# Side work one beat later on two engines, and the operand sums on even tiles: a decoder block in float32 on one core

## The chip, the cores and the metric

The kernel runs on one core of a Trainium2 chip. A core has five engines, each with its own queue of instructions that it works off in order: TensorE (PE, matrix products and transposes, with PEld for its weight loads), VectorE (DVE), ScalarE (ACT), GpSimd (POOL) and SyncE (SP, which here only starts transfers). They meet through semaphores: an instruction waits until a counter has a value, and holds up everything behind it on its engine. Transfers run on DMA engines beside all of them. The metric is the device time in microseconds (us), the median of three runs.

## The reference, cut to what matters

One layer, 2048 tokens, width 1024. A normalised input goes through one wide projection; its parts feed three branches (a state-space scan, a windowed attention in three dilations, an attention into 256 memory rows), which are gated, merged, projected and normalised.

```python
h = rms_norm(x, norm_g)
proj = h @ w_in                      # 68 tiles of 128 channels
y = s5_ssm(u_ssm, ...)               # tables per channel group, then a scan
for g, (window, dilation) in enumerate(((128, 1), (512, 4), (2048, 16))):
    o_g, lse_g = dilated_window_attention(qh[g], kh[g], vh[g], rel_bias[g], window, dilation)
    # s = q k^T / 8 + bias; p = exp(s - max) / sum; o = p v, in blocks of 128 queries
o_attn = concat(o_g * softmax_over_groups(lse_g)) * silu(z_attn)
p_mem = softmax(q_mem @ k_mem^T / sqrt(128)); o_mem = (p_mem @ v_mem) * silu(z_mem)
gates = sigmoid(gate_logits + b_gate)
merged = gates0 * (o_ssm @ w_br_ssm) + gates1 * (o_attn @ w_br_attn) + gates2 * (o_mem @ w_br_mem)
return rms_norm(x + merged @ w_out, final_norm_g)
```

## The kernel before, in words

Every large product is made of three float32r products (high by high, low by high, high by low), lines 138 to 140, in a helper that all stages share. One such triple on a 128x128 by 128x512 piece is three matmuls. So TensorE's main work is one long row of triples, and the program writes by hand, for each engine, what is put between them.

**First stage: tiles 2 to 27.** `project(n, c, half)` makes tile n in four chunks c. A chunk may start only when the copy of the chunk three before it is out of its PSUM bank (`evac_done`, ACT's `keep_chunk`, L1464). Beside the tiles from 4 on, twelve units of tables for the scan are made, one unit in two tiles (u = 0 on tiles 4 and 5, and so on). On DVE, `table_slot(n, c)` does in the even tile cosines of the unit before (slot 0), `powers_of` (also slot 0, some 13 short instructions, the last L1964), `matrices` (slot 1, it ends with `ca`, L1947) and in slot 3 `transposable` (`ba`) and `angles`; the rest is in the odd tile. TensorE uses `ca` after the first chunk of the odd tile (L2704). ACT's table functions wait for DVE's angles, and stand in one queue with `keep_chunk`. Tiles 6 to 11 are the values: they are turned on TensorE (L2691) and copied by DVE (L2086) one tile later.

**GpSimd in this stage.** It stores the finished tiles (L1176) and makes eight sets of operands (`make_operands(q)`, L1187 to L1197): four sums of two SBUF tensors, which need not wait for one another, then four that wait in turn, all 128x512, and one transfer of seven pieces. In its loop, the instructions of loop index n follow the store of tile n-1 (of tile n-2 among the values), so they start about when TensorE starts tile n. Before, the sets stand at n = 3, 3, 13, 15, 17, 19, 21, 23. They are read when tile 27 is made.

**Second stage: 40 blocks of seven products.** Gate and SiLU tiles are made in pairs by a scheme that takes seven products instead of eight, of sums and differences of quarter matrices. A product is one step v of four triples. On DVE a step is: an addition that needs the product before it (`add_u2`, `add_u3`, `add_c21`, `add_c22`, `add_c12`, lines 2294 to 2325; two steps of seven have none), then the side slots of the step, then the low half of a weight (`factor_lo`, L2276, which waits for ACT's high half, L1475). On ACT a step is the high half and the finishing functions of that step (L1492, L1498, L1502), then the side slots. The additions and the halves come back to TensorE: `bank_ready` and the wait on `wl_done` ahead of each product.

**Side slots and beats.** A side slot comes after every 3.5 triples, by `triples_before(j)` rounded down: eight slots in seven steps, so that over a period of eight the slot stands with 1, 1, 2, 2, 3, 3, 0, 0 triples of its step still to come, and the sixth and the seventh lie in the same step. From slot 128 on, a slot is a beat. The five engines each have a `side_beat(beat)`, and hand the small steps of the two attentions on from beat to beat by lags:

```python
def step_at(beat, lag):
    k, odd = divmod(beat - lag, 5)
    t = 2 * k + (odd == 3)
    return t if odd in (0, 3) and 0 <= t < NT_B else None
```

Batch t of the 40 attention batches so begins at beat 5k (even t = 2k) or 5k+3 (odd t = 2k+1). In that beat TensorE does `turn(t-1)` (transposes of the exponentials, L2810; waits for `e_done`, all exponentials of batch t-1), `scores(t)` (L2788, L2793; waits for `s_biased`) and `output(t-2)` (L2831; waits for `t_out`), in this order: lag 5 of t-2 falls on the same beat. So batch t is turned 3 beats after its scores if t is even, 2 beats after if t is odd. In between stand, on DVE, `negate_and_min(t)` (scale, bias and row minimum of both halves, L2164 and L2167) and on ACT `exponentials(t)` (L1563; each half waits for its minimum). DVE's `keep_turned(t-1)` (two copies, L2175) frees the banks of the transposes; its first copy waits also for `o_mm`, that is for `output(t-2)`, whose input it overwrites. The last eight batches have four blocks of 128 keys, and so eight exponentials instead of four.

The memory attention follows from beat 106 on with 32 steps of two beats: scores at lag 0, transposes at lag 3 and products at lag 5 on TensorE; maximum at 0, scaling at 1 and gating at 5 on DVE; exponentials at 0 and the copy at 3 on ACT. From beat 126 on DVE also weighs the attention's output.

Of the kernel before, what the change touches and what calls it, by code (L numbers as in the profile page):

```python
# [62 lines left out]
def build_program(nc, x_t, mem_t, x_n, mem_n, norm_g, mem_norm_g, final_g, w_in, w_kv, b_gate, ssm_par, ssm_d, w_glu, b_glu,  # L63
                  w_br, w_out, rel_bias, buckets, ident_c, anti_c, sign_c, steps_c, powers_c, y_out):
    ctx = ExitStack()
    with ctx:
# [197 lines left out]
        def value_tile(n):  # L264
            return n - N_VAL if 0 <= n - N_VAL < 6 else None
# [61 lines left out]
# [5 lines that stand above are left out]
# [34 lines left out]
        def mem_at(beat, lag):  # L366

            b, odd = divmod(beat - M0 - lag, 2)
            return b if odd == 0 and 0 <= b < NT_M else None
# [339 lines left out]
        with nc.Block() as block:  # L709
# [456 lines left out]
            def _(pool):  # L1166
# [147 lines left out]
                for n in range(2, N_Z):  # L1314
                    if value_tile(n - 2) is not None:
                        store_tile(n - 2)
                    if value_tile(n - 1) is None:
                        if n == 2:
                            store_tile(0)
                        store_tile(n - 1)  # L1320
                    for q in range(8):
                        if n == (3, 3, 13, 15, 17, 19, 21, 23)[q]:
                            make_operands(q)
                sum_s1(0)
                sum_s3(0)
                sum_s2(0)
# [67 lines left out]
            def _(act):  # L1394
# [207 lines left out]
                    nc.scalar.activation(pt[:, b % 2, :], psum[5 + b % 2][:, :], ACT.Copy).then_inc(mt_out, 1)  # L1602

                def side_beat(beat):
                    t = step_at(beat, 5)
                    if t is not None:
                        keep_output(t)
                    t = step_at(beat, 0)
                    if t is not None:
                        exponentials(t)  # L1610
                    b = mem_at(beat, 3)
                    if b is not None:
                        keep_turned(b)
                    b = mem_at(beat, 0)
                    if b is not None:
                        memory_exponentials(b)
                    if beat == C_EXP:
                        act.wait_ge(cmb, 6)
                        nc.scalar.activation(fe[:, :, :], fe[:, :, :], ACT.Exp).then_inc(cmb_exp, 1)
# [202 lines left out]
            def _(dve):  # L1822
# [411 lines left out]
                    nc.vector.tensor_tensor(oa[:, i, :], oa[:, i, :], zb[:, i, :], ALU.mult).then_inc(gated, 1)  # L2234

                def side_beat(beat):
                    t = step_at(beat, 0)
                    if t is not None:
                        negate_and_min(t)
                    t = turn_at(beat)  # L2240
                    if t is not None:
                        keep_turned(t)
                    if beat == A_END + 2:
                        dve.wait_ge(st_mm, 1)
                        dve.wait_ge(o_mm, NT_B)
                        nc.vector.tensor_copy(ptr[:, :, 0:2 * P],
                                              psum[3][:, :].rearrange("p (w c) -> p w c", w=2)).then_inc(st_out, 1)
                    b = mem_at(beat, 5)
                    if b is not None:
                        gate(b)  # L2250
                    b = mem_at(beat, 0)
                    if b is not None:
                        maximum(b)
                    b = mem_at(beat, 1)
                    if b is not None:
                        normalise(b)
                    if beat == C_EXP:
                        exponents()
                    if beat == C_EXP + 2:
                        weights()  # L2260
                    w = weigh_at(beat)
                    if w is not None:
                        weigh(w)
# [918 lines left out]
```

## Time and profile before

| | |
|---|---|
| median of 3 runs | 2438.44 us (2437.22 to 2441.66) |
| the profiled execution's own time | 2437.22 us |
| its span | 2435.4 us |
| TensorE busy | 2357.9 us, 97% |
| VectorE busy | 1805.2 us, 74% |
| ScalarE busy | 789.8 us, 32% |
| GpSimd busy | 508.0 us, 21% |
| mean granted TensorE clock | 0.989 |

The profiled execution took 1.8 us more than its span, which lies around the first and last instruction. Line numbers such as L138 are lines of the kernel, and a line can be that of a helper that many stages use. In a row of the timeline the first number is the start in us from the span's start, the second the time, both for the number of instructions after "x"; a bracket at the end gives how long the engine stood idle before it and what it waited for. Matmuls overlap: each is shown with 0.39 us, but they start 0.23 us apart.

### The profile page before, as it was taken

The page shows a single profiled execution, that of the slowest core. Times are in us where ns is not written, and L with a number is a line of the kernel's source. Part 1 is how long each engine was busy: PE and PEld are TensorE (multiplying, and loading weights), DVE is VectorE, ACT ScalarE, POOL GpSimd, SP SyncE. Part 2 cuts the span into 40 slices and gives each one's busy share as a digit, 9 for nine tenths or more (in the row PEclk, how much of TensorE's full clock was granted, in tenths as well). Part 3 has the DMA queues.
Part 4 walks back from the last instruction along what each step waited for, and adds up shares of the span by engine and source line. Part 5 has one row for each costly group of instructions (what it writes and reads, how often), then busy time and mean ns, then how long its engine had stood idle before and what let it go on. Part 6 is the DMA issues. An engine that isn't in the chain of part 4 may idle for free. (4 is left out here: it accounts for less than half of the span.)

```text
span 2435.4 us, 32929 instructions
## 1 busy us (share of the span) xinstructions
PE 2357.9 (97%) x12142; PEld 1903.8 (78%) x12142; DVE 1805.2 (74%) x3072; ACT 789.8 (32%) x1633; POOL 508.0 (21%) x560
## 2 busy tenths in 40 slices
PE   9999999999989998999999998999989999999998
PEld 8888877777867776777777776888768888888887
DVE  7366778888767789866777776688665778787776
ACT  5222122212242334335555565444452111110201
POOL 0120022242023343442232222233310000000000
PEclk9999999999999999999999999999989999999999
DMA  8242344444455566643433474689754865758571
GB/s 330 100 150 80 101 127 147 135 137 143 132 177 181 168 233 217 196 162 137 147 129 134 152 284 132 184 272 280 260 183 154 287 179 175 234 182 244 159 229 62
DMA packets 194627, 433.27 MB, mean 178 GB/s; under 512 B 29343, under 2 KB 74499, under 8 KB 184996
## 3 DMA queue, kind: packets, MB, share of 16 engines
q1 hardware_dynamic: 154852, 274.89, 35.7%
q0 software_dynamic: 38576, 154.19, 18.6%
q8 instruction: 97, 1.59, 0.3%
q10 hardware_dynamic: 1040, 2.10, 0.2%
q14 instruction: 62, 0.51, 0.1%
HBM read 284.95 MB, written 146.11 MB: 177 GB/s over the span
## 5 line engine op out<-in xcount | busy, mean ns | idle before, releaser
L138 PE MATMUL bank<-h_hi,w_hi 128*128 128x512 f32 (+1 forms) x2336 | 937.1, 401 | 46.6 <-DVE w_lo L2276 20.5
L140 PE MATMUL bank<-h_hi,w_lo 128*128 128x512 f32 (+1 forms) x2336 | 913.9, 391 | 0.0
L139 PE MATMUL bank<-h_lo,w_hi 128*128 128x512 f32 (+1 forms) x2336 | 912.5, 391 | 0.0
L138 PEld LDWEIGHTS bank<-h_hi,w_hi 128*128 128x128 f32 x2336 | 442.5, 189 | 156.1 <-issue 52.2
L140 PEld LDWEIGHTS bank<-h_hi,w_lo 128*128 128x128 f32 x2336 | 441.8, 189 | 94.2
L139 PEld LDWEIGHTS bank<-h_lo,w_hi 128*128 128x128 f32 x2336 | 442.7, 190 | 88.6 <-issue 1.2
L138 PE MATMUL bank<-h_hi 128*128 128x512 f32 (+1 forms) x688 | 266.1, 387 | 6.1 <-ACT keep L1502 2.1
L140 PE MATMUL bank<-h_hi,h_lo 128*128 128x512 f32 (+1 forms) x688 | 258.7, 376 | 0.0
L139 PE MATMUL bank<-h_lo,h_hi 128*128 128x512 f32 (+1 forms) x688 | 258.5, 376 | 0.0
L138 PEld LDWEIGHTS bank<-h_hi 128*128 128x128 f32 x688 | 130.0, 189 | 36.1 <-issue 11.4
L2276 DVE TENSOR_TENSOR w_lo<-w_raw,w_hi 128x512 fp32r<-128x512 f32 x159 | 121.7, 766 | 48.2 <-ACT w_hi L1475 48.2
L1475 ACT ACTIVATE w_hi<-w_raw 128x512 fp32r<-128x512 f32 x159 | 99.6, 627 | 160.2 <-PE bank L140 124.1
L139 PEld LDWEIGHTS bank<-h_lo,h_hi 128*128 128x128 f32 x688 | 130.1, 189 | 24.0 <-issue 1.4
L140 PEld LDWEIGHTS bank<-h_hi,h_lo 128*128 128x128 f32 x688 | 130.0, 189 | 23.8
L1464 ACT ACTIVATE ev<-bank 128x512 f32<-128x512 f32 x112 | 64.3, 592 | 209.1 <-PE bank L140 206.2
L1794 ACT ACTIVATE h_hi<-tb 128x512 fp32r<-128x512 f32 x32 | 20.2, 632 | 342.5 <-DVE tb L2501 342.5
L130 DVE CAST w_hi<-w_raw 128x1024 fp32r<-128x1024 f32 (+1 forms) x81 | 56.0, 692 | 78.6 <-PE bank L140 59.7
L1207 POOL TENSOR_TENSOR keep<-w_raw 128x512 f32<-128x512 f32 x40 | 57.9, 1448 | 252.1 <-DMA w_raw<-w_in 208.8
L1563 ACT ACTIVATE tsc<-tsc,stat 128x256 f32<-128x256 f32 (+1 forms) x192 | 88.4, 464 | 62.4 <-DVE stat L2167 62.4
L1362 POOL DMA_DIRECT2D gt<-proj_d x32 | 24.5, 766 | 390.6 <-DVE tb L2501 386.7
L2164 DVE SCALAR_TENSOR_TENSOR tsc<-bank,bias 128x512 f32<-128x512 f32 x80 | 54.7, 684 | 64.0 <-PE bank L2788 56.2
L132 DVE TENSOR_TENSOR w_lo<-w_raw,w_hi 128x1024 fp32r<-128x1024 f32 (+1 forms) x81 | 98.6, 1218 | 2.8
(302 smaller groups left out, 3167.7 us busy)
## 6 DMA issues: line engine op xcount, KB each, us to landing
w_raw<-w_in SPq DMA_DIRECT2D x160, 256.0 KB, 4.1
gt<-proj_d POOLq DMA_DIRECT2D x32, 768.0 KB, 7.8
proj_d<-ev POOLq DMA_DIRECT2D x22, 1024.0 KB, 4.9
proj_d<-ev POOLq DMA_DIRECT2D x81, 256.0 KB, 4.1
proj_d<-keep POOLq DMA_DIRECT2D x79, 256.0 KB, 3.7
lo_raw<-hx_d SPq DMA_DIRECT2D x18, 1024.0 KB, 7.9
w_raw<-w_br SPq DMA_DIRECT2D x32, 512.0 KB, 4.3
wx_raw<-w_br SPq DMA_DIRECT2D x32, 512.0 KB, 4.3
```

The lines of the kernel that those rows point to most:

```text
L130: nc.vector.tensor_copy(hi, raw[:, s, 0:kt, :]).then_inc(w_hi_done, 1)
L132: nc.vector.tensor_tensor(lo, raw[:, s, 0:kt, :], hi.bitcast(F32), ALU.subtract).then_inc(w_split[s], 1)
L138: nc.tensor.matmul(out, ah, bh, start=(start and n == 0), stop=False, skip_group_check=onto)
L139: nc.tensor.matmul(out, ah, bl, start=False, stop=False, skip_group_check=onto)
L140: last = nc.tensor.matmul(out, al, bh, start=False, stop=(stop and n == len(pairs) - 1), skip_group_check=onto)
L1207: nc.gpsimd.tensor_tensor(w_s1, w_a21, w_a22, ALU.add).then_inc(ws_done[0], 1)
L1362: pool.dma_start(gt[:, u % 2, :, :], src[n][:, :, chunk_cols(q)]).then_inc(gt_loaded[u % 2], 16)
L1464: nc.scalar.activation(dst, src, ACT.Copy).then_inc(evac_done, 1)
L1475: nc.scalar.activation(factor(b, i)[0], FACTOR_RAW[i], ACT.Copy).then_inc(wh_done[0], 1)
L1563: nc.scalar.activation(e, e, ACT.Exp, bias=stat[:, 0, at:at + 1], scale=-1.0, accum_out=stat[:, 1, at:at + 1]).then_inc(e_done, 1)
L2164: nc.vector.scalar_tensor_tensor(out, sc, -SCALE, bi, ALU.mult, ALU.add).then_inc(s_biased, 1)
L2276: nc.vector.tensor_tensor(lo, FACTOR_RAW[i], hi.bitcast(F32), ALU.subtract).then_inc(wl_done[0], 1)
```

## The change

Two things are edited, and both move instructions; none is added or removed.

The eight `make_operands` calls of GpSimd go to n = 6, 8, 10, 12, 14, 16, 18 and 20: all on even tiles.

In the second stage, each piece of side work on ACT and DVE comes one beat later than before: on ACT `keep_output` (5 to 6), `exponentials` (0 to 1), the memory's `keep_turned` (3 to 4) and `memory_exponentials` (0 to 1); on DVE `negate_and_min` (0 to 1), the attention's `keep_turned` (one beat later, and now ahead of `negate_and_min`), `gate` (5 to 6), `maximum` (0 to 1) and `normalise` (1 to 2). TensorE's, GpSimd's and SyncE's beats stay.

```diff
@@ GpSimd, the loop over the tiles of the first stage
-                    for q in range(8):
-                        if n == (3, 3, 13, 15, 17, 19, 21, 23)[q]:
-                            make_operands(q)
+                    q, odd = divmod(n - 6, 2)
+                    if 0 <= q < 8 and odd == 0:
+                        make_operands(q)
@@ ScalarE, side_beat
-                    t = step_at(beat, 5)
+                    t = step_at(beat, 6)
                     if t is not None:
                         keep_output(t)
-                    t = step_at(beat, 0)
+                    t = step_at(beat, 1)
                     if t is not None:
                         exponentials(t)
-                    b = mem_at(beat, 3)
+                    b = mem_at(beat, 4)
                     if b is not None:
                         keep_turned(b)
-                    b = mem_at(beat, 0)
+                    b = mem_at(beat, 1)
                     if b is not None:
                         memory_exponentials(b)
@@ VectorE, side_beat
-                    t = step_at(beat, 0)
+                    t = turn_at(beat - 1)
+                    if t is not None:
+                        keep_turned(t)
+                    t = step_at(beat, 1)
                     if t is not None:
                         negate_and_min(t)
-                    t = turn_at(beat)
-                    if t is not None:
-                        keep_turned(t)
...
-                    b = mem_at(beat, 5)
+                    b = mem_at(beat, 6)
                     if b is not None:
                         gate(b)
-                    b = mem_at(beat, 0)
+                    b = mem_at(beat, 1)
                     if b is not None:
                         maximum(b)
-                    b = mem_at(beat, 1)
+                    b = mem_at(beat, 2)
                     if b is not None:
                         normalise(b)
```

VectorE before, around `negate_and_min` of batch 13 (the four rows L2164 and L2167); L2294 and L2325 are `add_u2` and `add_c12`, L2276 is `factor_lo`, `s_mm` counts TensorE's scores, `t_mm` its transposes, `o_mm` its outputs, `mm_done` its products, `scaled` DVE's own additions:

```order
L2294 TENSOR_TENSOR ev<-bank,keep 128x512 [waits c12_stored1,evac_done,mm_done]
L2164 SCALAR_TENSOR_TENSOR tsc<-bank,bias 128x512 [waits t_mm,s_mm]
L2167 TENSOR_REDUCE stat<-tsc 128x2 [waits s_biased]
L2164 SCALAR_TENSOR_TENSOR tsc<-bank,bias 128x512
L2167 TENSOR_REDUCE stat<-tsc 128x2 [waits s_biased]
L2175 COPY ptr<-bank 128x8x64 [waits t_mm,o_mm]
L2175 COPY ptr<-bank 128x8x64 [waits t_mm]
L2276 TENSOR_TENSOR w_lo<-keep,w_hi 128x512 [waits root_done]
L2325 TENSOR_TENSOR ev<-bank,ev 128x512 [waits scaled,mm_done]
```

The same place after the change:

```order
L2294 TENSOR_TENSOR ev<-bank,keep 128x512 [waits c12_stored1,evac_done,mm_done]
L2276 TENSOR_TENSOR w_lo<-keep,w_hi 128x512 [waits root_done]
L2325 TENSOR_TENSOR ev<-bank,ev 128x512 [waits scaled,mm_done]
L2175 COPY ptr<-bank 128x8x64 [waits t_mm,o_mm]
L2175 COPY ptr<-bank 128x8x64 [waits t_mm]
L2164 SCALAR_TENSOR_TENSOR tsc<-bank,bias 128x512 [waits t_mm,s_mm]
L2167 TENSOR_REDUCE stat<-tsc 128x2 [waits s_biased]
L2164 SCALAR_TENSOR_TENSOR tsc<-bank,bias 128x512
L2167 TENSOR_REDUCE stat<-tsc 128x2 [waits s_biased]
```

A `factor_lo` and the addition of the next step, with its wait for the product of this one, have come ahead of the two copies, and the copies ahead of the minimum.

GpSimd before, from the fourth store of a tile on (L1176 with `proj_d` is a plain tile, with `v_d` a tile of values):

```order
L1176 DMA proj_d<-ev 128x2048 x3
L1176 DMA v_d<-ev 128x2048 x6
L1176 DMA proj_d<-ev 128x2048
L1187 TENSOR_TENSOR hx<-h_hi,h_lo 128x512 x4
L1190 TENSOR_TENSOR hx<-hx 128x512
L1192 TENSOR_TENSOR hx<-hx 128x512
L1193 TENSOR_TENSOR hx<-hx 128x512
L1195 TENSOR_TENSOR hx<-hx 128x512
L1197 DMA hx_d<-hx 128x7x512
```

GpSimd after the change, from the first store of a values tile on:

```order
L1176 DMA v_d<-ev 128x2048
L1187 TENSOR_TENSOR hx<-h_hi,h_lo 128x512 x4
L1190 TENSOR_TENSOR hx<-hx 128x512
L1192 TENSOR_TENSOR hx<-hx 128x512
L1193 TENSOR_TENSOR hx<-hx 128x512
L1195 TENSOR_TENSOR hx<-hx 128x512
L1197 DMA hx_d<-hx 128x7x512
L1176 DMA v_d<-ev 128x2048 x2
```

A set of sums now stands behind every second store, among the values too, where there was none. TensorE's row is the same instruction by instruction.

## Rows read from the trace of the kernel before

**Rows 1.** The page: the span, and engines' busy time.

```profile
span 2435.4 us, 32929 instructions
...
PE 2357.9 (97%) x12142; PEld 1903.8 (78%) x12142; DVE 1805.2 (74%) x3072; ACT 789.8 (32%) x1633; POOL 508.0 (21%) x560
```

**Rows 2.** Waits of PE, 350 to 600 us: what for, total, times, longest.

```profile
PE bank L138 <- ACT ev L1464: 6.7, 6, 1.7
PE bank L2704 <- DVE ca L1947: 5.2, 3, 1.7
```

**Rows 3.** Timeline of PE: the last of those three waits for `ca`.

```profile
590.96 0.41 PE L2704 MATMUL bank<-ca,bb 128*16 128x128 f32 x8 [1.73 <-DVE ca L1947]
```

**Rows 4.** Timeline of POOL and DVE at operand set 4, tile 17.

```profile
442.08 5.03 POOL L1187 TENSOR_TENSOR hx<-h_hi,h_lo 128x512 f32<-128x512 f32 x4
...
452.29 1.29 POOL L1195 TENSOR_TENSOR hx<-hx 128x512 f32<-128x512 f32 x1
...
441.83 5.84 DVE L1925 TENSOR_TENSOR ba<-pw_ar,bb 128x512 f32<-128x512 f32 x1
```

**Rows 5.** Timeline of DVE: a short instruction beside operand set 1.

```profile
138.53 1.30 DVE L1925 TENSOR_TENSOR sm_th<-par,sm_dt 128x4 f32<-128x4 f32 x1
```

**Rows 6.** Timeline of POOL, DVE, PE at tiles 26 and 27, no set beside.

```profile
655.54 0.53 POOL L1176 DMA_DIRECT2D proj_d<-ev  x1 [22.29 <-ACT ev L1464]
...
656.62 0.68 DVE L1925 TENSOR_TENSOR cs<-cs 128x512 f32<-128x512 f32 x1
...
660.35 0.23 DVE L1964 TENSOR_TENSOR pw_t<-sm_ldt,powers 128x68 f32<-128x68 f32 x1
...
673.49 0.76 DVE L1947 TENSOR_TENSOR ca<-ca,tmp 128x576 f32<-128x576 f32 x1
...
681.74 0.41 PE L2704 MATMUL bank<-ca,bb 128*16 128x128 f32 x8
```

**Rows 7.** Timeline of DVE and PE at tiles 10 and 11, among the values.

```profile
296.91 0.76 DVE L1947 TENSOR_TENSOR ca<-ca,tmp 128x576 f32<-128x576 f32 x1
...
303.08 0.41 PE L2704 MATMUL bank<-ca,bb 128*16 128x128 f32 x8
```

**Rows 8.** Timeline of PE, then DVE, then ACT, batch 13.

```profile
1236.70 0.88 PE L2788 MATMUL bank<-ka,qa 64*64 64x192 f32 x16
1237.51 1.09 PE L2831 MATMUL bank<-ptr,va 128*64 128x128 f32 x16
...
1239.10 0.40 PE L140 MATMUL bank<-h_hi,h_lo 128*128 128x512 f32 x1
...
1243.53 0.71 PE L2810 MATMUL bank<-ident,tsc 64*128 64x64 f32 x16
...
1237.64 0.69 DVE L2164 SCALAR_TENSOR_TENSOR tsc<-bank,bias 128x512 f32<-128x512 f32 x1 [2.83 <-PE bank L2788]
...
1240.29 1.28 DVE L2175 COPY ptr<-bank 128x512 f32<-128x512 f32 x2
...
1242.08 0.68 DVE L2325 TENSOR_TENSOR ev<-bank,ev 128x512 f32<-128x512 f32 x1
...
1241.32 0.19 ACT L1563 ACTIVATION_READ_ACCUMULATOR tsc<-tsc,stat 128x1 f32 x1
```

**Rows 9.** Waits of PE, 1124 to 1400 us, batches 0 to 31.

```profile
PE bank L138 <- DVE w_lo L2276: 3.2, 4, 1.0
```

**Rows 10.** Timeline of ACT: first and last exponential of batch 32's eight.

```profile
1402.66 0.40 ACT L1563 ACTIVATE tsc<-tsc,stat 128x128 f32<-128x128 f32 x1 [3.44 <-DVE stat L2167]
...
1405.38 0.39 ACT L1563 ACTIVATE tsc<-tsc,stat 128x128 f32<-128x128 f32 x1
```

**Rows 11.** Windows: length; busy PE, PEld, DVE, ACT, POOL; PE clock; DMA share; GB/s.

```profile
1454.00:1466.00 12.00, 9.89 (x72) 7.93 (x72) 9.38 (x13) 9.32 (x29) 1.09 (x2) 0.86 0.85 332
1467.00:1479.00 12.00, 8.59 (x72) 6.66 (x72) 11.93 (x15) 9.98 (x26) 4.73 (x4) 1.00 0.25 89
1503.00:1725.00 222.00, 221.87 (x1036) 184.69 (x1036) 172.02 (x336) 103.08 (x254) 73.84 (x91) 0.99 0.76 235
```

## The prediction

> **What bounds the kernel.** I read the page first: TensorE is busy 2357.9 of 2435.4 us [rows 1], so 77 us is all that shorter waits could give, and any edit counts only as far as TensorE waits longer or less, or its clock falls. The reader should then take the waits of TensorE stage by stage. In the stage of tables it waits 6.7 us for ACT's `keep_chunk` and 5.2 us for `ca` [rows 2]; beside the attention batches 0 to 31 it waits for a weight's low half, 3.2 us [rows 9]; in the memory stage it is busy 221.87 of 222 us [rows 11]. No attention row stands among those waits: all of what the change delays is now in time, and the question is by how much. That is read from the timeline around one batch [rows 8], and the price of a clock that falls from windows behind a wait [rows 11].
>
> **Attention batches: the delay.** Let T be the end of a batch's scores, 1236.70 + 0.88 = 1237.58 in rows 8. The output that follows ends at 1238.60, T+1.02. The next batch is turned at 1243.53, T+5.95, with seven triples between, so a triple takes (1243.53 − 1238.60)/7 = 0.70 us. The slot of rows 8 has one triple of its step left, whose last matmul ends at 1239.10 + 0.40, T+1.92; with r triples left a product ends at T + 1.22 + 0.70r.
>
> Before, the minimum starts at once, at 1237.64, and the last accumulator read of the exponentials ends at 1241.32 + 0.19 = 1241.51: 3.87 us from one to the other, and 2.0 us ahead of the turn. After the change DVE reaches the minimum of an odd batch only behind the side slot's step boundary: it must first do the next step's addition, which waits for the product (0.06 + 0.6 us), then the two copies (1.28 in rows 8 where nothing holds them; I take 1.2). So
>
> minimum starts at X = T + 1.22 + 0.70r + 0.06 + 0.6 + 1.2, exponentials end at X + 3.87, turn is due at T + 5.95.
>
> The eight positions of a slot have r = 1, 1, 2, 2, 3, 3, 0, 0, and odd batches visit each once in eight. With an addition behind the slot: r = 1 (two positions) X = T+3.8, wait 1.7 each; r = 2 (one) 2.4; r = 3 (one) 3.1. Four positions have no wait for a product between: in one the two slots share a step, two have r = 0 with the product done already, and one step has no addition. There the copies still wait for the output at T+1.02, so X = T+2.3 and the wait is 0.2, three times; for the r = 2 position without addition I take 0.55, because ACT does that product's high half and finishing ahead of the exponentials (no row has it alone: between 0.2 as its neighbours, and 2.4 as with an addition). Sum: 3.4 + 2.4 + 3.1 + 0.6 + 0.55 = 10.05 us for eight odd batches, **20.1** for the sixteen of the first 32.
>
> The last eight batches have eight exponentials: 1402.66 to 1405.77 [rows 10], 3.1 us, which makes X+3.87 into X+4.6. Their four odd batches fall on positions worth 2.4, 1.7, 0.2 and 0.55: with 0.75 more each, and one more 0.3 for ACT's queue, 8.2. Even batches are turned one beat later, at T+8.0 to T+8.7, so only the r = 2 and r = 3 positions miss, by 0.35: 1.5 in all. New waits: 20.1 + 8.2 + 1.5 = **+29.8 us**. Bounds: 0, if the addition is no real stop there (below), and 20 odd batches × 3.1 = 62, if all wait like the worst.
>
> **The clock.** The window behind the 2.1 us wait at 1454 has a granted clock of 0.86: 0.14 × 12 = 1.7 us lost. The window behind a 3.0 us wait has 1.00 [rows 11]. So a wait sometimes costs a drop and sometimes not. Six of the new waits are 2.4 us or longer (I give each 0.8 of a drop), five are about 1.7 (0.3 each): 6.3 × 1.7 = **+10.7**. Bounds: 0, and all eleven, 18.7.
>
> **What goes in that stage.** The low half stands behind fewer side ops on DVE now (a `factor_lo` has come ahead of copies and minimum in the order), so I take all four waits of rows 9 as gone: **−3.2** (between 0 and −3.2).
>
> **Operand sets.** A set is 11.5 us of GpSimd (442.08 to 453.58 [rows 4]). Its four unwaited sums hold one DVE operation for their whole 5.03 us: the one of 5.84 us, which is 0.68 to 0.76 for the same size when alone [rows 4, 6]; after that small DVE operations take about one GpSimd sum each (1.30 against 0.23 [rows 5, 6]). The sets at odd tiles 13 to 23 meet the even tile's leftovers and angles, which explains the 5.2 us behind `ca` and, through ACT's table functions in one queue with `keep_chunk`, the 6.7 [rows 2, 3]. I give each of those three waits one drop at the 1.7 of rows 11, 5.1, so that the stage now costs 11.9 + 5.1 = 17.0.
>
> At even tiles the set begins with the store, 655.54 + 0.53 in the pattern of tile 26, and runs to 667.6. DVE starts cosines there (656.62), then powers until 660.58, then matrices until 674.25; TensorE needs `ca` at 681.74: 7.5 us to spare [rows 6], among the values 303.08 − 297.67 = 5.4 [rows 7]. During the set DVE gets one operation through in the first 5 us, then one or two small ones per sum of 1.3 us: at 667.6 it stands where it stood undisturbed at 658.9, so it is 8.7 us late (6 to 11 by how many small ones slip between). Four plain tiles: 8.7 − 7.5 = 1.3 each with rounding, 5.2; the first set, at n = 6, about 0.8; the three among the values, whose short tiles carry less DVE work beside, about 0.3 each. Sum 6.9, and 2 for the clock: 8.9 instead of 17.0, **−8.1**. Bounds: 6 us late leaves nothing, −17; 11 us late gives 4 × 3.5 + 2.9 + 3 × 3.1 = 26 and up to seven drops of 1.7, 38 instead of 17, +21. The sets that stood at n = 3 gained nothing: no table unit runs there.
>
> By the Trainium skill, "SBUF — State Buffer", section "Who interferes with whom", the pair of ports that VectorE and GpSimd share is held for one whole instruction, and the one that issues first blocks the other. Rows 4 differ: one DVE operation of 5.84 us lies across four sums. If engines took turns sum by sum instead, the eight sums would let eight DVE operations through (some 4 us of them), DVE would be 11.5 − 4 = 7.5 us late, just its slack, and this term would be −17 and the time 2459. I give that 0.15, inside the forecast's own range.
>
> **Memory attention and the rest: 0.** The same one beat goes from its slack, but its lags are three and two beats of two, and 221.87 of 222 us busy [rows 11] says nothing there is close. If that cover is gone it is the chain maximum, normalise, exponentials, 32 times; I keep 0 to +6 for it. TensorE's, GpSimd's and SyncE's beats do not move, so no transfer starts elsewhere than before.
>
> **Sum.** 29.8 + 10.7 − 3.2 − 8.1 = +29.2 on 2437.2, the profiled execution's time: 2466.4. The median of the runs is 1.2 above the profiled one, 2467.6: **2468 us**.
>
> **Rivals.**
> 1. *The delay is hidden and the tables gain: faster.* Place: DVE's queue behind the side slot. If the additions do not stop the minimum (products are done earlier than my reading of the order, X = T+2.3 everywhere) the odd batches cost 20 × 0.2 = 4 at most, no drop follows, and −3.2 and −8.1 stay. It decides as soon as X is under T+2.1 for the average odd batch. 2438.4 − 11 = 2427 (2431 with the 4). For it: in rows 8 the addition at 1242.08 is reached with nothing in its way. Against it: its product has to end first, T+1.92 at the earliest of those positions.
> 2. *Balanced.* The waits come in at about a third (11), as where exponentials of the first half let the transposes begin in part: 11 − 11 = 0, 2438. Against it: the turn waits for all of them.
> 3. *Every odd batch drops the clock.* Waits under 1 us also cost a window: 20 × 1.7 = 34 instead of 10.7, with the waits unchanged: 2491. For it: the window at 1454 fell after only 2.1 us; against: none fell at 1467 after 3.0 [rows 11].
> 4. *The tables get worse too.* D = 11: +21 instead of −8.1, 2468 + 29 = 2497. For it: the longest stretch in rows 4. Against: the small operations of powers.
> 5. *The change doesn't do what it says.* It may not move ACT's exponentials in time at all, since they wait for the minimum wherever they stand in the queue. That is so, and already in the sum: the exponentials follow DVE in X + 3.87. It has no chance of its own; DVE's order shows the minimum behind the addition.
>
> **Numbers.** Forecast 0.55; rival 1 0.12; rival 2 0.10; rival 3 0.13; rival 4 0.10. The likeliest case alone spans 2452 to 2485 (waits 20 to 38, drops 5 to 18). The range takes in part of the rivals on both sides: 2430 to 2492, leaving out most of rival 1's lower half and most of rival 4. A change of 0.2%, 5 us, is about what a measurement of this kernel tells from none: faster 0.12, the same 0.10, slower 0.78.
>
> **What would show it.** In the profile after: a new line among TensorE's waits, the transposes (L2810) behind ACT's exponentials, about 30 us, sitting at odd batches with 1.7 to 3.1 us at four positions of eight and about 0.2 at the others; the four waits for the low half gone; 1503 to 1725 still full (shifted); windows at 0.8 to 0.9 clock behind the long waits; in the tables stage the wait for `ca` at tiles 7 to 21 instead of 13 to 23, and `keep_chunk`'s smaller. Wrong would be: no wait at L2810 (then the additions are no stop), waits of L2810 at even batches as well (then my beat for the copies is off), a wait for `ca` above 3 us (D near 11), or any wait in the memory stage.

## The result, and the profile after

The changed kernel takes 2477.1 us (median of 4, 2471.0 to 2479.8) against 2438.1 before: a ratio of 1.0153, with a 95% interval of 1.0132 to 1.0176. It is 39 us slower; 2468 was forecast, with a range of 2430 to 2492 and 0.78 on slower. The profiled execution of it took 2479.4, with a span of 2477.6, so 42.2 of span is what the two traces have to account for.

The page of the changed kernel, the same two lines as [rows 1]:

```profile
span 2477.6 us, 32929 instructions
...
PE 2366.7 (96%) x12142; PEld 1910.2 (77%) x12142; DVE 1820.4 (73%) x3072; ACT 792.0 (32%) x1633; POOL 510.2 (21%) x560
```

TensorE's row is the same, yet it is 8.8 us busier and 33 us more idle. The one is work done at a lower clock, the other is waits. What it waits for, in the waits of PE of the changed kernel (columns: us in total, times, longest), first from the first attention batch to the last transposes (1129 to 1530), then the tables' stage (200 to 660):

```profile
PE bank L2810 <- ACT tsc L1563: 35.5, 21, 4.7
PE bank L138 <- DVE h_lo L2282: 1.3, 1, 1.3
...
PE bank L2704 <- DVE ca L1947: 8.9, 6, 2.9
PE bank L2691 <- DVE ev L2086: 3.3, 2, 1.7
```

L2810, the transposes, waited 2.1 us in all for the exponentials before; it is 35.5 now, and the four waits of [rows 9] are gone. `ca` was waited for 5.2 us and ACT's chunks 6.7 [rows 2], 11.9 together; now it is 8.9 for `ca` and 3.3 for a thing that was not there before, VectorE's copy of turned values, 12.2 together.

Because TensorE does the same instructions in the same order, the start of one instruction can be looked up in both traces, and the difference says how much was lost by then. Five rows of the changed kernel's timeline of PE, four for the table below and, the fourth of them, a wait of 6 us at the first transposes of the memory attention, which was not there before:

```profile
678.91 0.41 PE L2704 MATMUL bank<-ca,bb 128*16 128x128 f32 x8
1129.14 0.56 PE L2788 MATMUL bank<-ka,qa 64*64 64x192 f32 x8
1519.02 1.12 PE L2810 MATMUL bank<-ident,tsc 64*128 64x64 f32 x16 [4.72 <-ACT tsc L1563]
1555.07 1.11 PE L2862 MATMUL bank<-ident,em 128*128 128x128 f32 x4 [6.03 <-DVE em L2194]
1607.82 1.13 PE L2874 MATMUL bank<-pt,mem_room 128*128 128x256 f32 x4 [2.46 <-ACT pt L1602]
```

and of the kernel before (the first instruction is in [rows 6], at 681.74):

```profile
1124.53 0.56 PE L2788 MATMUL bank<-ka,qa 64*64 64x192 f32 x8
1480.34 1.12 PE L2810 MATMUL bank<-ident,tsc 64*128 64x64 f32 x16
1562.33 1.02 PE L2874 MATMUL bank<-pt,mem_room 128*128 128x256 f32 x4
```

| stretch | offset at its end | its own part | forecast |
|---|---|---|---|
| tables, to 681.74 | −2.8 | −2.8 | −8.1 |
| blocks before the first batch, to 1124.53 | +4.6 | +7.4 | 0 |
| attention batches, to 1480.34 | +38.7 | +34.1 | +37.3 |
| handover and first memory steps, to 1562.33 | +45.5 | +6.8 | 0 |
| the rest | +42.2 | −3.3 | 0 |

The first two lines have to be read with care. Eight kernels of the experiments below (2 to 9) change nothing ahead of the first attention batch. Their profiled executions stand at −2.4 to +0.1 at tile 27, and lose 1.4 to 5.7 from there to the first batch. So the −2.8 is hardly outside what the trace of the kernel before differs by from others of the same instructions, and of the 7.4 the larger part is the same.

The windows of the attention stretch, before and then after (columns as in [rows 11]), part the 34 us:

```profile
1124.00:1482.00 358.00, 346.43 (x2825) 270.47 (x2826) 273.35 (x400) 211.09 (x571) 99.01 (x108) 0.99 0.46 159
```
```profile
1129.00:1520.00 391.00, 353.81 (x2818) 275.69 (x2816) 279.51 (x400) 212.53 (x571) 100.95 (x107) 0.97 0.43 146
```

TensorE is idle 358 − 346.4 = 11.6 us before and 391 − 353.8 = 37.2 after: 25.6 more. The lost clock is 3.4 us before and 15.4 after (one minus the granted clock, summed over windows of 6 us, the last of them reaching to 1484 and 1525): 12 more. Such a loss, behind the first and the last long wait of the changed kernel:

```profile
1145.00:1157.00 12.00, 9.92 (x66) 7.69 (x67) 7.31 (x13) 5.25 (x19) 0.00 (x0) 0.72 0.09 26
1516.00:1528.00 12.00, 8.98 (x52) 7.38 (x53) 8.41 (x11) 5.08 (x19) 2.09 (x1) 0.72 0.07 24
```

Each is 0.28 × 12 = 3.4 us. From 1147 to 1153, right behind the wait, the granted clock is 0.50, the lower of the two levels (1.2 of 2.4 GHz). The drop behind the last wait falls after the instruction at 1519.02, so the 37.6 is 3 us more than the 34.1 of the table.

### The profile page after: what moved, and what is told of

Read it like the earlier page. It is cut to its first block and busy times, and to the rows that moved or that the text cites. A ratio compares the mean times of both kernels' runs of the same rounds, so it can differ in the third digit from the quotient of the medians.

```text
span 2477.6 us, 32929 instructions
## 1 busy us (share of the span) xinstructions
PE 2366.7 (96%) x12142; PEld 1910.2 (77%) x12142; DVE 1820.4 (73%) x3072; ACT 792.0 (32%) x1633; POOL 510.2 (21%) x560
## 5 line engine op out<-in xcount | busy, mean ns | idle before, releaser
L2276 DVE TENSOR_TENSOR w_lo<-w_raw,w_hi 128x512 fp32r<-128x512 f32 x159 | 124.9, 786 | 55.0 <-ACT w_hi L1475 55.0
L130 DVE CAST w_hi<-w_raw 128x1024 fp32r<-128x1024 f32 (+1 forms) x81 | 71.0, 876 | 92.8 <-PE bank L140 75.2
L1176 POOL DMA_DIRECT2D proj_d<-ev x22 | 12.1, 551 | 437.2 <-ACT ev L1464 437.2
```

Of the source, the lines that this page charges most:

```text
L130: nc.vector.tensor_copy(hi, raw[:, s, 0:kt, :]).then_inc(w_hi_done, 1)
L2276: nc.vector.tensor_tensor(lo, FACTOR_RAW[i], hi.bitcast(F32), ALU.subtract).then_inc(wl_done[0], 1)
```

## The waits, one position after the other

The odd batches of the first cycle of eight and of most of the second, timeline of PE, the waits at L2810 alone:

```profile
1147.08 1.12 PE L2810 MATMUL bank<-ident,tsc 64*128 64x64 f32 x16 [3.33 <-ACT tsc L1563]
1168.19 0.71 PE L2810 MATMUL bank<-ident,tsc 64*128 64x64 f32 x16 [1.63 <-ACT tsc L1563]
1186.08 0.71 PE L2810 MATMUL bank<-ident,tsc 64*128 64x64 f32 x16 [0.16 <-ACT tsc L1563]
1204.08 0.71 PE L2810 MATMUL bank<-ident,tsc 64*128 64x64 f32 x16 [0.94 <-ACT tsc L1563]
...
1242.71 1.12 PE L2810 MATMUL bank<-ident,tsc 64*128 64x64 f32 x16 [3.71 <-ACT tsc L1563]
1264.70 0.71 PE L2810 MATMUL bank<-ident,tsc 64*128 64x64 f32 x16 [1.63 <-ACT tsc L1563]
...
1282.30 0.71 PE L2810 MATMUL bank<-ident,tsc 64*128 64x64 f32 x16 [0.17 <-ACT tsc L1563]
1302.18 0.71 PE L2810 MATMUL bank<-ident,tsc 64*128 64x64 f32 x16 [2.35 <-ACT tsc L1563]
```

Odd batches begin at beats 3, 8, 13 and so on, so they take the eight positions of the forecast in the order 2.4, 1.7, 0.2, 0.55, 0.2, 3.1, 1.7, 0.2, and then again from 2.4. The fifth of the first cycle shows no wait; the second cycle goes on after 2.35 with 1.66, 0.17, 1.32, none, 3.02, 1.65 and none. The even batches of the two cycles wait 0.28 to 0.31 in four places, forecast with 0.35. One step of the chain can be read at batch 13, the place of [rows 8] (timeline of PE, DVE and ACT):

```profile
1258.57 0.40 PE L140 MATMUL bank<-h_hi,h_lo 128*128 128x512 f32 x1
...
1259.00 0.69 DVE L2325 TENSOR_TENSOR ev<-bank,ev 128x512 f32<-128x512 f32 x1 [3.13 <-PE bank L140]
1259.61 1.28 DVE L2175 COPY ptr<-bank 128x512 f32<-128x512 f32 x2
1260.80 0.68 DVE L2164 SCALAR_TENSOR_TENSOR tsc<-bank,bias 128x512 f32<-128x512 f32 x1
...
1264.46 0.18 ACT L1563 ACTIVATION_READ_ACCUMULATOR tsc<-tsc,stat 128x1 f32 x1
```

VectorE stands 3.13 us in front of the addition, for the product that ends at 1258.97; then come the addition, the two copies, and 1.8 us after its start the minimum. Its bracket names TensorE's product, not the scores, which had been in their bank since 1257.05. With this as T, the product ends at T+1.92, the minimum starts at T+3.75 and the last exponential ends at T+7.59 (1264.64); T+1.92, T+3.78 and T+7.65 were forecast.

## Experiments

Each kernel was timed beside the kernel before on the same chip. The brackets give the 95% interval of the ratio.

**1. The sets alone**

```diff
-                    for q in range(8):
-                        if n == (3, 3, 13, 15, 17, 19, 21, 23)[q]:
-                            make_operands(q)
+                    q, odd = divmod(n - 6, 2)
+                    if 0 <= q < 8 and odd == 0:
+                        make_operands(q)
```

> Only the eight operand sets are moved to tiles 6, 8, ... 20; all beats as before. Theory A (the trace of the changed kernel read stage by stage): 8.1 us better among the plain tiles, 5.3 us worse among the tiles of values, where the transposes of values wait 1.65 us twice for VectorE's copy, so 2.8 us ahead when the second stage begins; and TensorE's waits for the low half of a weight between 700 and 1124 us, 4 us longer in all, come with it, since that stage is the first thing the sets touch: 2438 - 2.8 + 7.4 = 2443. Rival B: those longer waits are no part of the sets but chance of one execution: 2435. Rival C (my prediction's term): -8.1, 2430.

2439.5 us (11 runs), ratio 0.9997 [0.9989, 1.0006]: no change. Offset at tile 27 −1.7, at the first batch +0.9. The waits of PE in 200 to 660 are those of the changed kernel:

```profile
PE bank L2704 <- DVE ca L1947: 9.3, 6, 2.9
PE bank L2691 <- DVE ev L2086: 3.3, 2, 1.7
```

None of the three times is met: the 2439.5 lies between theory A (2443) and rival B (2435). My prediction's term, −8.1 and 2430, is out. The gain that theory A reads in the tables' stage is not shown: −1.7 here, and kernels that leave the sets alone stand at −2.4 to +0.1. Its second part fails: the stretch to the first batch costs 2.6 here, not 7.4. What the sets did move is seen inside the stage. At tile 13 this kernel is 5.8 us later than before and the changed one 5.3, where the eight kernels with the old sets lie within −0.5 and +1.1; by tile 27 this has been made up.

**2. The beats alone** (the change without its first hunk)

> Only the side beats are moved as in the change; operand sets as before. Theory A: 2477.1 - 4.6 = 2472 to 2473, with the time at the first attention batch as before (1124.5 us). Rival B (the longer waits between 700 and 1124 us are chance): 2477 + 2.8 = 2480 less some 5 of chance, 2475. In both, TensorE's waits for the exponentials are 35 us in all, 1.65 at the positions with one triple left, 3.0 to 3.7 with three left.

2476.6 us (5 runs), 1.0160 [1.0138, 1.0181]. The whole loss is in the beats. It does not tell A from B by its time, but the stage between the tables and the first batch costs +3.5 here, and +1.4 to +5.7 in the seven kernels after it, and in none of these is anything changed before the first batch. So the profiled execution of before was on the low side of this stage, and 7.4 is mostly what chance adds to one execution. The waits at L2810 are 35.8 us in 23, as in the changed kernel.

**3. The attention's beats alone**

```diff
@@ ScalarE, on before
-                    t = step_at(beat, 0)
+                    t = step_at(beat, 1)
                     if t is not None:
                         exponentials(t)
@@ VectorE
-                    t = step_at(beat, 0)
-                    if t is not None:
-                        negate_and_min(t)
-                    t = turn_at(beat)
+                    t = turn_at(beat - 1)
                     if t is not None:
                         keep_turned(t)
+                    t = step_at(beat, 1)
+                    if t is not None:
+                        negate_and_min(t)
```

> On before, only the attention's negate_and_min, keep_turned (ahead of it) and exponentials come one beat later; keep_output, the memory attention and the sets stay. Theory: all of the attention's loss and none of the handover's: +34 (waits +25, clock +9), 2472, and the wait of the first memory transposes 2.5 us or more shorter than the 6.0 of the changed kernel. Rival: the wait of 6.0 comes from the attention's delays themselves and stays.

2480.4 us (4 runs, 2472.8 to 2483.3), 1.0158 [1.0140, 1.0177], 8 us more than expected. Idle time in the stretch is 37.5 us, as in the second kernel (37.2) and the changed one (37.2); the lost clock is 23.0 us here, 11.9 in the second (each counted through the drop behind the last wait) and 15.4 in the changed one. The windows of the third kernel and of the second:

```profile
1126.00:1524.00 398.00, 360.54 (x2812) 280.69 (x2812) 281.90 (x400) 213.97 (x571) 99.90 (x108) 0.95 0.41 144
```
```profile
1126.00:1515.00 389.00, 351.79 (x2820) 274.37 (x2822) 279.24 (x400) 212.50 (x571) 101.68 (x107) 0.98 0.42 147
```

The same waits bring a different number of drops from one execution to the next; the runs of the second kernel spread over 17 us and those of this one over 11, where before spread over 8 in 21 runs. That this kernel's median lies 3 us above the whole change's is within both intervals. So the medians cannot part the loss between the two attentions: this kernel costs 42 us and the fourth 7, 49 together, and the second, which has both edits, 38. The wait of 6.0 at the first memory transposes is absent, so the rival is out.

**4. The memory's beats and the output's copy alone**

```diff
@@ ScalarE, on before: keep_output, keep_turned, memory_exponentials
-                    t = step_at(beat, 5)
+                    t = step_at(beat, 6)
...
@@ VectorE: gate 5 to 6, maximum 0 to 1, normalise 1 to 2
```

> On before, only keep_output of the attention, and the memory's maximum, normalise, exponentials, keep_turned and gate come one beat later. Theory: the last output's store starts one beat (2.4 us) later, the stores of the sums wait for it, and the first maximum for those, so the first memory transposes wait some 2 to 4 us (before: none): 2441 to 2442. Rival (my prediction): one beat of slack is there, 0, 2438.

2445.5 us (11 runs), 1.0029 [1.0020, 1.0038]: 7 us slower, more than expected. The wait at the first transposes is there, and 2.5 us at L2874 some 50 us later, as in the changed kernel. The timeline of PE of this kernel:

```profile
1516.55 1.11 PE L2862 MATMUL bank<-ident,em 128*128 128x128 f32 x4 [6.30 <-DVE em L2194]
...
1569.56 1.13 PE L2874 MATMUL bank<-pt,mem_room 128*128 128x256 f32 x4 [2.52 <-ACT pt L1602]
```

**8. The output's copy alone** (`keep_output` 5 to 6, on before)

> On before, only ScalarE's copy of an attention output (keep_output) comes one beat later. Theory: the last output's store, for which the stores of the softmax sums wait, and for these the memory's first maximum, starts 2 to 2.5 us later; the maximum was DMA-bound already (VectorE waited 10.4 us for it), with 2.0 us to spare before the transposes, so the first memory transposes now wait 1 to 4 us, and a drop of the clock may follow: 2440 to 2442. Rival: the store's landing is not what the maximum hangs on and the wait is the memory's own lag: 2438.

2437.2 us (12 runs), 0.9993 [0.9984, 1.0002]. The theory falls: ScalarE's copy of the last output starts 2.4 us later (1495.05 against 1492.63), but GpSimd's queue comes to its store only behind another one (1495.60 before, 1495.50 here), so the store starts just 0.3 us later, the first maximum 1.0 later, and nothing waits at L2862. One thing it does: TensorE's 3.5 us wait for the queries (`qm`), which all kernels with `keep_output` at 5 show, is gone.

**9. The memory's beats alone**

> On before, only the memory attention's maximum, normalise, exponentials, keep_turned and gate come one beat later. Theory: its first maximum is bound by the landing of the sums at 1509 us whatever its beat, so no wait of 6 us at the first transposes, and only the 2.5 us at the products (for ScalarE's copy of the transposes) with one drop: 2438 + 2.5 + 1.7 = 2442. Rival: the 6.3 us belong to these lags: 2446, and nothing is left for the output's copy.

2443.2 us (11 runs), 1.0019 [1.0010, 1.0027]: the forecast of 2442 holds, and so does "no 6 us wait". But the wait at L2874 is 4.6, not 2.5. The rows of ScalarE just ahead of it, before and then in this kernel:

```profile
1556.82 0.60 ACT L1602 ACTIVATE pt<-bank 128x512 f32<-128x512 f32 x1 [1.60 <-PE bank L2862]
1565.66 0.63 ACT L1475 ACTIVATE w_hi<-w_raw 128x512 fp32r<-128x512 f32 x1 [8.24 <-DMA w_raw<-w_in]
```
```profile
1567.13 0.63 ACT L1475 ACTIVATE w_hi<-w_raw 128x512 fp32r<-128x512 f32 x1 [9.53 <-DMA w_raw<-w_in]
1567.67 0.58 ACT L1602 ACTIVATE pt<-bank 128x512 f32<-128x512 f32 x1
```

The copy of the transposes has changed places with a weight's high half, and this half waits 8 to 9 us for its weight, which comes behind the transfers of the attention's weighing on SyncE's queue (1546 to 1558 in before). Before, the wait was ACT's alone; now TensorE's product waits behind it. So the memory's beats alone bring the wait at L2874 (4.6 here, 2.5 in kernel 4; kernel 8 shows 0.65). The 6.3 at L2862 needs both parts: in 9 TensorE comes to the transposes late because of its 3.7 us for the queries, so `em` is there in time; in 4 that wait is gone, TensorE is there at 1510.25, and VectorE's maximum starts at 1513.15 against 1509.39 before. Why the sums land 4 us later there than in 8 and 9 was not settled.

**5. The minimum ahead of the copies, both one beat later**

```diff
@@ VectorE, on the third kernel
-                    t = turn_at(beat - 1)
-                    if t is not None:
-                        keep_turned(t)
                     t = step_at(beat, 1)
                     if t is not None:
                         negate_and_min(t)
+                    t = turn_at(beat - 1)
+                    if t is not None:
+                        keep_turned(t)
```

> As the third kernel (attention's side work one beat later, nothing else changed), but with the minimum ahead of the two copies, still both one beat later. Theory (the minimum starts when the product, the next step's addition and then the copies are done): it starts 1.2 us earlier, so 13 waits of 1.3 to 4.7 us fall by 1.2 each and eight small ones go: TensorE's waits for the exponentials 34 -> 17 us, drops of the clock become fewer, 2480 - 17 - 8 = 2455. Rival (what delays the exponentials is ACT's queue, not DVE's row): the waits stay above 28.

2454.0 us (4 runs), 1.0059 [1.0044, 1.0074], and 17.9 us at L2810: both within 1 us of what was expected. But who is waited for has changed; waits of PE, 1129 to 1530:

```profile
PE bank L2810 <- DVE ptr L2175: 10.0, 8, 2.3
PE bank L2810 <- ACT tsc L1563: 7.9, 6, 3.5
```

With the copies last, the transposes wait for their banks. My 17 came from the exponentials alone and was right in size partly by luck.

**6. Only the exponentials one beat later**

> On before, only ScalarE's exponentials come one beat later; VectorE's minimum stays. Theory: ScalarE then starts them behind the next product's high half and finishing functions, at T+3.1 with one triple left to T+4.5 with three, so only the positions with two and three triples left miss the turn, by 0.3 to 1 us, and the last eight batches by 0.7 more: 6 us of waits, few drops, 2446. Rival (the beat itself costs, on either engine): 30 us of waits and 2470 or more.

2442.5 us (10 runs), 1.0017 [1.0007, 1.0026], 3.8 us slower, with 2.3 us in five waits at L2810 (6 expected). ScalarE's queue is not what delays them.

**7. Copies and minimum ahead of the addition**

```diff
@@ VectorE, on the third kernel: taken out of side_beat, and
                 for v in range(N_STEPS):
                     row, at = divmod(v, NPR)
+                    if product_at(v) is not None:
+                        for j in slots_in(v):
+                            attend(j - 8 * (N_GATE - N_Z))
                     if at == 0:
                         add_c22(row - 1)
```

> As the third kernel (the copies and the minimum one beat later, in this order), but on VectorE they stand ahead of the step's addition instead of behind it. Theory (the addition, with its wait for the product, is what stops the minimum): the minimum starts at T+2.3 at every position, waits for the exponentials fall from 34 to about 7 us, the additions come 2 to 3 us later, which may cost 0 to 10 in waits for banks: 2445 to 2455. Rival (DVE is simply late in its row, or ScalarE's queue holds the exponentials): waits of L2810 stay above 20.

2449.9 us (5 runs), 1.0041 [1.0027, 1.0055]. Waits of PE, 1129 to 1530 (lines were added, so the transposes are L2815 here):

```profile
PE bank L2815 <- ACT tsc L1563: 14.8, 19, 4.7
```

It was 33.6 in the third kernel, and 7 had been expected. Thirteen of the nineteen are 0.16 to 0.48 us: the beat is the same as in the third kernel, the additions alone stand elsewhere, and the waits of 1.6 are 0.17. What stays is 2.7 at the first odd batch, 1.6 at the first position with three triples left, and 7.6 in the last four odd batches. At the first two the copies stand behind a `factor_lo` that waits 3.39 and 1.18 us for ScalarE's high half and then takes 2.16 and 2.25 us; in the second cycle it takes 0.69, and the same two positions wait 0.18 and 0.22. So the addition is the main stop, though not the only one.

**10. The sums of a set in turn**

```diff
@@ GpSimd, on the first kernel
...
+                        if m:
+                            pool.wait_ge(*count(hx_sum, 8 * q + m))
                         nc.gpsimd.tensor_tensor(to, h_hi..., h_lo..., ALU.add)
```

> As the first kernel (sets at tiles 6 to 20, beats as before), but each of a set's four independent sums now waits for the one before, as the last four do already. Theory (one DVE operation is held as long as GpSimd's sums follow one another without a gap, and gets in at each gap): DVE operations beside the first four sums take about 1.2 us each instead of one of 4.3, three more get through, VectorE is 1 to 2 us less late, and the 11.9 us of waits for ca and for the values' copies fall to 5 or less: 2439.5 - 8 = 2431. Rival (what is blocked is blocked for a sum either way, and the sets only grow by the semaphores' time, some 0.1 each): waits unchanged, 2439 to 2440.

(`m` counts the four sums of the loop.) 2432.6 us (12 runs), 0.9974 [0.9965, 0.9983]: 6.3 us faster than before, with the sets moved and one wait in a loop, where the move alone brought nothing. Timeline of DVE beside the first set on a plain tile, in the first kernel and then in this one; the first row of each is the same instruction:

```profile
379.48 4.29 DVE L1925 TENSOR_TENSOR sm_ldt<-par,sm_dt 128x4 f32<-128x4 f32 x1 [1.41 <-ACT sm_dt L1547]
383.80 0.16 DVE L1925 TENSOR_TENSOR sm_th<-par,sm_dt 128x4 f32<-128x4 f32 x1
383.99 1.15 DVE L1931 TENSOR_SCALAR sm_t<-sm_th 128x4 f32<-128x4 f32 x1
```
```profile
377.54 0.55 DVE L1928 TENSOR_TENSOR sm_ldt<-par,sm_dt 128x4 f32<-128x4 f32 x1 [1.41 <-ACT sm_dt L1550]
378.13 0.16 DVE L1928 TENSOR_TENSOR sm_th<-par,sm_dt 128x4 f32<-128x4 f32 x1
378.32 1.15 DVE L1934 TENSOR_SCALAR sm_t<-sm_th 128x4 f32<-128x4 f32 x1
379.51 0.17 DVE L1932 TENSOR_SCALAR sm_t<-sm_t 128x4 f32<-128x4 f32 x1
379.71 1.14 DVE L1940 SCALAR_TENSOR_TENSOR sm_th<-sm_t,sm_th 128x4 f32<-128x4 f32 x1
```

A four-column operation that takes 0.16 us alone is held 4.29 us while four sums follow each other without a wait: GpSimd's run of four goes from 378.70 to 383.73, and the operation ends at 383.77. With a wait between the sums one VectorE operation goes in at each, sometimes two. The waits for `ca` and for the values' copies are 7.0 and 1.9 us (9.3 and 3.3 in the first kernel). By the Trainium skill, "SBUF — State Buffer", section "Who interferes with whom", the shared port pair is held for the whole instruction. The second block agrees (1.15 us beside a sum of about 1.3); the first differs, and shows a run of unwaited instructions that holds it to the run's end.

**11. The same, sets at their old tiles**

> As before in everything (sets at tiles 3, 3, 13, ... 23), but a set's four independent sums wait for one another. Theory (a wait between two sums lets a VectorE operation in, wherever the set stands): the operation of 5.84 us falls to under 2, the waits for ca and for ACT's chunk copies (11.9 us) fall by 3 to 5: 2438.5 - 4 = 2434.5. Rival (it only helps on even tiles, where the short operations are): 2438.

2437.1 us (11 runs), 0.9992 [0.9983, 1.0001]: not told from no change. All waits for `ca` are gone, but those for ACT's chunk copies grew from 6.7 to 11.1 us, in 12 waits. Together that is 11.1 for 11.9, and the gain of 4 that the theory expected is not there. The offset at tile 27 is −3.2. The operation of 5.84 us is indeed gone: those beside the set, 128x512 as it was, take 1.65 each. What TensorE waits for has moved to ScalarE's copies.

**12. In turn, and none beside the values**

```diff
-                        if n == (3, 3, 13, 15, 17, 19, 21, 23)[q]:
+                        if n == (3, 3, 14, 16, 18, 20, 22, 24)[q]:
```

> As the tenth kernel (beats as before, sums in turn), but with the sets at tiles 3, 3, 14, 16, 18, 20, 22, 24, so none beside the values. Theory: the 3.9 us lost by tile 13 there go, the two sets at 22 and 24 cost 1.2 to 2 each in units that had none: 2432.6 - 3.9 + 3.2 = 2432. Rival (a set on tile 22 or 24 costs as one at 14 to 20 does, where waits of 1 to 2.3 us remain, with their drops): 2434. Both are faster than before; if it is not under 2437 the whole reading of the sets is wrong.

2431.5 us (5 runs), 0.9965 [0.9953, 0.9978]: 7.6 us faster than the kernel before, and some 46 faster than the changed one. Waits of PE, 200 to 660:

```profile
PE bank L2707 <- DVE ca L1950: 8.0, 6, 2.2
```

The wait for values' copies is gone. That it beats the tenth kernel is not shown: 1 us, within both intervals.

## Why the prediction was right, and where it was not

**Attention waits: right, place by place, in the first 32 batches.** There 20.1 us was forecast for the odd ones, and 21.7 measured; the four waits for the low half went, −3.2, as forecast. Over the whole stretch idle time was to grow by 29.8 − 3.2 = 26.6 and grew by 25.6, but this near match is in part luck, since two misses of 4 to 5 us in the last eight batches cancel (next paragraph). At the positions with one triple left 1.7 was forecast and 1.63, 1.66, 1.63 and 1.65 measured; with two left and an addition 2.4 (3.33, 2.35), with three 3.1 (3.71, 3.02), without an addition 0.2 (0.16, 0.17). The 3.33 and the 3.71 are larger than their like of the second cycle because VectorE comes to the place late: its low half has waited 2.73 and 2.15 us for ScalarE's high half (in the first case behind a table load) and then takes 2.16 and 2.26 us. Kernel 7 shows the cause, kernel 6 that ScalarE's own beat is not it. The position bounded by 0.2 and 2.4 and taken as 0.55 measured 0.94 and 1.32: a mis-sized term, 1.2 us in all.

**The last eight batches: under-sized.** 8.2 us was forecast for four odd batches; 3.12, 2.41, 2.28 and 4.72 were measured, 12.5. The first two are the forecast's 3.15 and 2.45. In the last two the operand halves of the next stage (L2282, 2.35 to 3.44 us each) stand ahead of the copies in VectorE's row; my chain had only an addition there. Against these 4.3 us, 5.0 came back: the same halves were waited for 6.3 us before and 1.3 after, which I had not counted either. The even batches there, part of the 1.5 forecast, showed no wait.

**The clock: right in size.** +10.7 forecast, +12.0 in the changed kernel, +8.5 and +19.6 in kernels 2 and 3; that the middle one came so near is chance too. Not every long wait brings a drop (none follows the 3.02 at 1396), and the longest (3.3, 3.7, 4.7) brought 3.4 us each, twice my price. The price of 1.7 and the "sometimes" had been read from two waits of before; a third, of 3.27 us at 1479, is followed by a drop of 1.7 as well. Kernel 3's execution went part of the way to rival 3's 34.

**Tables: the step that failed.** The waits were to fall from 11.9 to 6.9 us, and are 12.2. The clock's part fell from 5.2 us (5.1 taken) to 3.4 (2 forecast). The four sets beside plain tiles cost 2.92, 0.82, 2.41 and 1.10 us of waits for `ca`, 7.2 where 1.3 each, 5.2, was forecast. The first set and the three among the values cost 0.7, 1.65, 1.65 and 1.0, 5.0 where 0.8 + 0.9 was forecast. What I missed there is a second consumer: VectorE's copy of turned values stands in the same row behind the delayed operations, and TensorE waits for it (1.65 us twice), whatever slack `ca` has. The sum is nothing that the medians show (kernel 1), and an offset of −1.7 to −2.8 in two traces, where traces with the old sets have −2.4 to +0.1.

**Memory and the rest at 0: wrong.** The changed kernel lost 6.8 us there by 1562, kernels 4 and 9 cost 7 and 4.4 by their medians, which is at the edge of the "0 to +6" that I kept. A wait in the memory stage was one of the signs of being wrong that I had named, and there are two, 6.0 and 2.5 us. The step was that 221.87 of 222 us busy "says nothing there is close". A full stretch of TensorE says that no wait is late, not how nearly. For the second wait, the cover that was gone was ScalarE's: a copy that went ahead of an 8 us wait for a weight now goes behind it. The first hangs on when the sums land, and its cause stays open in part (kernel 9). Against the two stands TensorE's wait of 3.5 us for the queries, which is gone.

**What offset what.** The forecast's +29.2 became +39, and the tables are by far the largest part of the miss: −8.1 became nothing that kernel 1's median shows. All beats together were forecast at 37.3, and kernel 2 costs 38.3. That this one fits so well is an offset again, in the traces at least: handover and memory brought +7 where 0 was forecast, and the attention 3 less than its term. The +7.4 ahead of the first batch are mostly the chance of two executions, since kernels without a change there show +1.4 to +5.7 against the same profile; of this the medians hold little.

## What to carry to other kernels

When a piece of side work is moved by a beat, list what now stands ahead of it in its engine's row and what each of these waits for: the price is that wait's end plus the row between, minus the slack of the consumer, and it repeats with the period of the schedule. Do this for every consumer on the delayed engine and for every engine moved; a stretch without any wait is no proof of slack. And a run of GpSimd instructions that need not wait for each other may still be better off with a wait between, if VectorE has short operations beside it.

## What had not been expected of the hardware

Four GpSimd sums of 1.26 us issued without a wait held one VectorE operation 4.29 us (alone 0.16); with waits between, operations beside them took 1.15 to 1.33 us, or 0.16 in a gap. The same waits of TensorE, 37.2 to 37.5 us in a stretch, brought 11.9, 15.4 and 23.0 us of lost clock in three executions, with most drops worth 1.7 or 3.4 us, so a kernel with many waits of 1.6 to 3.7 us is known less well from one execution than one without.
